# Down projections of two SwiGLU blocks by a seven-product scheme

## Chip, cores and metric

The kernel runs on one core of one Trainium2 chip. The metric is the device time of one execution in microseconds (us).

## What is computed

One inference step of a one-layer decoder, in float32, for 1024 prompt tokens and 8 sample tokens (1032 rows in all, `D_MODEL` = 1024, `D_FF` = 2816). The reference, cut to what matters here:

```python
def swiglu(x, w_gate, w_up, w_down):
    return (jax.nn.silu(x @ w_gate) * (x @ w_up)) @ w_down

h = x + 0.5 * swiglu(rmsnorm(x, ffn1_norm), ffn1_w_gate, ffn1_w_up, ffn1_w_down)
p = rmsnorm(h, mix_norm) @ w_in
...                      # an S5 state-space group and a short convolution on p
h = h + jnp.concatenate([s_out, c_out], axis=-1) @ w_out
h = h + 0.5 * swiglu(rmsnorm(h, ffn2_norm), ffn2_w_gate, ffn2_w_up, ffn2_w_down)
```

The change concerns `@ w_down` of both feed-forward blocks (FFN).

## The kernel before

**Precision.** Each product of two float32 tiles is three matmuls (`product3`, L1004 to L1006): high part by high part, high by low, low by high. ScalarE copies a raw tile to its rounded high part (`U_hi`, `DQH`, `HH`) and VectorE or GpSimd subtracts it from the raw tile for the low part (`U_lo`, `DQ_lo`, `HL`). The tokens stand along the columns in three blocks of 344. I call the three matmuls of one 128x128 weight tile by 344 columns a **beat**.

**Pairs and passes.** The 22 blocks of 128 hidden channels of an FFN are taken two at a time, a pair. The first FFN takes its first four blocks in another way and then 9 pairs, the second FFN 11 pairs. A pair has two passes: g0 makes the gate, g1 the up projection. After the first pair of an FFN, each pass is 11 products of four beats, 44 beats, in the order V1a, V1b, M1, M2, M6, M5, M7, V2a, M3, M4, V2b (`ORDER`). This is already a Strassen-Winograd scheme for the gate and up projections, with weights mixed by GpSimd (`make`: S1 to S4, each waiting until PE has done with the slot).

**Down projection.** It lags by one pair: in pass g0 of pair p, PE mixes in the 24 tiles of pair p-1 (`TILE_AFTER`: one tile after every 1.6 product beats, from beat 5 on). A tile is one output block of 128 channels by 344 tokens, summed over the pair's two channel blocks: two beats. The tiles alternate between two PSUM banks (`bank_down`), and VectorE adds each to the residual `HT` (`pair_add`, L2329). Tile n waits for the addition of tile n-2 (`pair_free`). The weights of a pair come in four quarters of 256 output columns. The last pair of each FFN has its 24 tiles after the passes.

**VectorE's queue** is written out by hand in `ffn_passes` and runs strictly in order: the additions of a product's four beats come first, then what belongs to that product: combinations of partial sums from PSUM (`c11`, `c22`, `c12`), gate times up (`mul`, `mul_sum`), low parts of weights (`unit_lo`, `quarter_lo`) and of h (`h_lo2`). GpSimd makes S1 to S4 and the low parts of A21, A22 and S4 of the next pass, each as soon as PE or ScalarE allows.

## Time and profile before

| what | value |
|---|---|
| median of 3 runs | 1815.75 us (1815.69 to 1816.22) |
| the profiled execution | 1815.54 us, its span 1813.7 us |
| granted TensorE clock, mean | 0.998 |
| busy: PE | 1795.7 us (99%) |
| busy: DVE (VectorE) | 1030.8 us (57%) |
| busy: POOL (GpSimd) | 639.2 us (35%) |
| busy: ACT (ScalarE) | 597.6 us (33%) |

The span runs from the first to the last instruction on the core. PE's busy time counts a pipelined matmul until its result is written, so consecutive rows overlap; the pace is read from the starts. SP (SyncE) issues most transfers.

### The profile page before, as it was taken

The page shows a single profiled execution, that of the slowest core. Times are in us where ns is not written, and L with a number is a line of the kernel's source. Part 1 is how long each engine was busy: PE and PEld are TensorE (multiplying, and loading weights), DVE is VectorE, ACT ScalarE, POOL GpSimd, SP SyncE. Part 2 cuts the span into 40 slices and gives each one's busy share as a digit, 9 for nine tenths or more (in the row PEclk, how much of TensorE's full clock was granted, in tenths as well). Part 3 has the DMA queues.
Part 4 walks back from the last instruction along what each step waited for, and adds up shares of the span by engine and source line. Part 5 has one row for each costly group of instructions (what it writes and reads, how often), then busy time and mean ns, then how long its engine had stood idle before and what let it go on. Part 6 is the DMA issues. An engine that isn't in the chain of part 4 may idle for free.

```text
span 1813.7 us, 30511 instructions
## 1 busy us (share of the span) xinstructions
PE 1795.7 (99%) x12169; PEld 1783.0 (98%) x12169; DVE 1030.8 (57%) x1726; ACT 597.6 (33%) x1155; POOL 639.2 (35%) x669
## 2 busy tenths in 40 slices
PE   8999999999999999999999999999999999999998
PEld 7999999999999999999999999999999999999998
DVE  6658755554554554823774768555455455544546
ACT  7411322232323233532112455223233323323324
POOL 2687232332333222203994221233233322323321
PEclk9999999999999999999999999999999999999999
DMA  6132111112111111455114501111212111111112
GB/s 171 36 128 101 46 41 53 53 41 60 41 59 48 47 53 39 143 127 123 47 41 125 154 14 53 53 53 43 62 37 60 47 47 53 47 53 48 53 48 94
DMA packets 162494, 119.68 MB, mean 66 GB/s; under 512 B 10242, under 2 KB 156226, under 8 KB 161844
## 3 DMA queue, kind: packets, MB, share of 16 engines
q1 hardware_dynamic: 157012, 110.36, 20.7%
q0 software_dynamic: 864, 5.28, 0.9%
q10 hardware_dynamic: 4480, 2.10, 0.5%
q8 instruction: 99, 1.62, 0.4%
q14 instruction: 39, 0.32, 0.1%
HBM read 102.01 MB, written 15.72 MB: 65 GB/s over the span
## 4 chain that ended last, share of the span: by engine, by line
PE 96%; DVE 2%; ACT 1%; issue 0%; POOL 0%; DVEq 0%; POOLq 0%
PE bank_pair L1004 21%; PE bank_pair L1006 21%; PE bank_pair L1005 21%; PE bank_down L1004 10%; PE bank_down L1006 10%; PE bank_down L1005 10%; DVE HT L2104 1%; DVE XL L2127 1%; PE bank_pair L1387 0%; PE bank_pair L1360 0%; PE bank_pair L1480 0%; PE bank_pair L1379 0%; PE bank_pair L1112 0%; DVE S L2121 0%; PE bank_down L1154 0%
## 5 line engine op out<-in xcount | busy, mean ns | idle before, releaser
L2329 DVE SCALAR_TENSOR_TENSOR HT<-bank_down,HT 128x344 f32<-128x344 f32 (+2 forms) x480 | 246.3, 515 | 369.1 <-PE bank_down L1006 367.1
L1004 PE MATMUL bank_down<-HH,DQH 128*128 128x344 f32 (+2 forms) x924 | 296.0, 320 | 0.0
L1005 PE MATMUL bank_down<-HL,DQH 128*128 128x344 f32 (+2 forms) x924 | 295.0, 319 | 0.0
L1004 PE MATMUL bank_pair<-XHM,U_hi 128*128 128x344 f32 x720 | 230.5, 320 | 1.9 <-issue 1.7
L1006 PE MATMUL bank_pair<-XHM,U_lo 128*128 128x344 f32 x720 | 229.8, 319 | 0.0
L1005 PE MATMUL bank_pair<-XLM,U_hi 128*128 128x344 f32 x720 | 229.5, 319 | 0.0
L2898 POOL TENSOR_TENSOR U_raw<-AST 128x512 f32<-128x512 f32 x36 | 55.1, 1531 | 433.4 <-PE bank_pair L1006 397.4
L1006 PE MATMUL bank_down<-HH,DQ_lo 128*128 128x344 f32 (+2 forms) x624 | 199.7, 320 | 0.0
L1004 PE MATMUL bank_pair<-XH,U_hi 128*128 128x344 f32 x608 | 194.3, 320 | 0.0
L1006 PE MATMUL bank_pair<-XH,U_lo 128*128 128x344 f32 x608 | 194.1, 319 | 0.0
L1005 PE MATMUL bank_pair<-XL,U_hi 128*128 128x344 f32 x608 | 194.0, 319 | 0.0
L1004 PE MATMUL bank_pair<-XH,WH 128*128 128x344 f32 x576 | 186.7, 324 | 5.1 <-DVE XL L2127 4.9
L1544 ACT ACTIVATE U_hi<-U_raw 128x512 fp32r<-128x512 f32 x224 | 138.9, 623 | 159.1 <-POOL U_raw L2898 131.6
L2916 POOL TENSOR_TENSOR U_lo<-AST,U_hi 128x512 fp32r<-128x512 f32 x74 | 106.6, 1443 | 228.5 <-ACT U_hi L1544 228.5
L1006 PE MATMUL bank_pair<-XH,WL 128*128 128x344 f32 x576 | 184.2, 320 | 0.0
L1005 PE MATMUL bank_pair<-XL,WH 128*128 128x344 f32 x576 | 184.2, 320 | 0.0
L1004 PEld LDWEIGHTS bank_down<-HH,DQH 128*128 128x128 f32 x924 | 173.7, 188 | 0.2
L1005 PEld LDWEIGHTS bank_down<-HL,DQH 128*128 128x128 f32 x924 | 173.6, 188 | 0.1
L2316 DVE TENSOR_TENSOR U_lo<-U_raw,U_hi 128x512 fp32r<-128x512 f32 x186 | 155.1, 857 | 0.0
L1005 PE MATMUL bank_pair<-XLX,U_hi 128*128 128x344 f32 x448 | 143.3, 320 | 0.0
L1006 PE MATMUL bank_pair<-XHX,U_lo 128*128 128x344 f32 x448 | 143.2, 320 | 0.0
L1004 PE MATMUL bank_pair<-XHX,U_hi 128*128 128x344 f32 x448 | 142.8, 319 | 0.0
(335 smaller groups left out, 3983.8 us busy)
## 6 DMA issues: line engine op xcount, KB each, us to landing
DQ_raw<-in_ffn_w_down SPq DMA_DIRECT2D x52, 256.0 KB, 2.8
U_raw<-in_ffn_w_gate SPq DMA_DIRECT2D x40, 256.0 KB, 3.0
AST<-in_ffn_w_gate SPq DMA_DIRECT2D x40, 256.0 KB, 3.0
U_raw<-in_ffn_w_up SPq DMA_DIRECT2D x40, 256.0 KB, 2.9
AST<-in_ffn_w_up SPq DMA_DIRECT2D x40, 256.0 KB, 3.0
RAW<-in_w_in SPq DMA_DIRECT2D x16, 512.0 KB, 4.5
DQR<-in_ffn_w_down SPq DMA_DIRECT2D x25, 256.0 KB, 2.8
X<-in_x_prompt SPq DMA_DIRECT2D x8, 512.0 KB, 9.0
```

Source lines behind the costliest of these rows:

```text
L1004: pe.matmul(out, wh, xh, start=first, stop=False, skip_group_check=onto)
L1005: pe.matmul(out, wh, xl, start=False, stop=False, skip_group_check=onto)
L1006: return pe.matmul(out, wl, xh, start=False, stop=last, skip_group_check=onto)
L1544: act.activation(UH[slot][:, :], src[:, :], ACT.Copy).then_inc(u_hi, 1)
L2104: ins = dve.tensor_tensor(ht, tile, ht, ALU.add)
L2127: dve.tensor_tensor(XL[:, c, cols(tb)], ring(i), f(XH[:, c, cols(tb)]), ALU.subtract).then_inc(xn_low, 1)
L2316: dve.tensor_tensor(UL[slot][:, :], raw[:, :], f(UH[slot][:, :]), ALU.subtract).then_inc(unit_ready[slot], 1)
L2329: dve.scalar_tensor_tensor(ht, DB[at % 2][:, 0:rows.stop - rows.start], 0.5, ht, ALU.mult, ALU.add).then_inc(pair_free, 1)
L2898: ins = pool.tensor_tensor(UR[S1][:, :], AST[0][:, :], AST[1][:, :], ALU.add)
L2916: pool.tensor_tensor(UL[slot][:, :], raw[:, :], UH[slot][:, :].bitcast(F32), ALU.subtract).then_inc(unit_ready[slot], 1)
```

## The change

For 18 of the 20 pairs (all but the last of each FFN) the tiles of two of the three token blocks are computed by the seven-product scheme, one quarter at a time. A quarter holds a 2x2 arrangement of weight tiles, the pair's h a 2x2 arrangement of blocks over two token blocks. `DOWN_STEPS` lists nine steps of a quarter: seven of one beat, and two of two beats for the third token block as before. Three steps go on top of what is already in their bank (`True`). Each step's bank is added to one output tile, so there are 36 additions a pair instead of 24, and step n still waits for the addition of step n-2. The steps are mixed into pass g0 after beats 9 to 42 (`STEP_AFTER`), about one after each beat.

VectorE makes the mixed weights of a quarter (`mix_quarter`: four instructions of 128 columns, two of which wait for an earlier one), ScalarE their high part (`sums_hi`), VectorE their low part (`sums_lo`, 512 columns). VectorE mixes h (`mix_h`: T1 to T4, 344 columns each), ScalarE makes 9 high parts of h instead of 6, VectorE 9 low parts instead of 6. The low parts of S2 and S3 of the next pair are moved from the end of g1 to the start of g0. Additions stand in the queue in the places that `STEP_AFTER` gives; `mix_quarter` stands right behind additions 8, 17 and 26 of a g0, `quarter_lows` (two subtractions of 512 columns) behind additions 12, 21 and 30. The small table `CBT` moves into space of the new tiles, and some semaphores are merged.

```diff
+DOWN_STEPS = [((("W", A11, B11),), False, (0, 1)), ((("S", S1, T1),), False, (1, 2)),
+              ((("S", S2, T2),), True, (0, 2)), ((("S", S4, B22),), True, (0, 2)),
+              ((("S", S3, T3),), True, (1, 2)), ((("W", A12, B21),), False, (0, 1)),
+              ((("W", A22, T4),), True, (1, 1)), ((("W", A11, B13), ("W", A12, B23)), False, (0, 0)),
+              ((("W", A21, B13), ("W", A22, B23)), False, (1, 0))]
+STEPS = 4 * len(DOWN_STEPS)
+STEP_AFTER = [9 + 34 * n // STEPS for n in range(STEPS)]
+MIX_BEHIND = [len(DOWN_STEPS) * (q + 1) - 1 for q in range(3)]
+LOWS_BEHIND = [n + 4 for n in MIX_BEHIND]
+BLOCK_OF = {B13: (0, 0), B11: (0, 1), B21: (1, 1), B22: (1, 2), B23: (1, 0)}
+FORMS = [B13, B11, T1, T3, B22, B21, T4, T2, B23]
+PLAIN_FORMS = [B13, B11, T1, T3, B22, B23, B21, T4, T2]
+MIXED = [T3, T1, T2, T4]
+PLAIN_MIXED = [T1, T3, T2, T4]
...
                 elif n >= 3:
-                    sp.wait_ge(pair_full, 6 * (n - 2))
+                    sp.wait_ge(pair_full, quarter_end(n - 3))
...
+            def pair_step(p, n):
+                q, s = divmod(n, len(DOWN_STEPS))
+                parts, onto, _ = DOWN_STEPS[s]
+                k = 4 * p + q
+                pe.wait_ge(dq_ready, k + 1)
+                at = step_base(p) + n
+                out = bank_of(at)[:, 0:TW]
+                for x, (where, unit, form) in enumerate(parts):
+                    if where == "S":
+                        pe.wait_ge(ds_ready, mixed_quarters(k) + 1)
+                    pe.wait_ge(h_split, form_base(p) + forms_of(p).index(form) + 1)
+                    hi, lo = down_part(k, where, unit)
+                    last = product3(out, hi, lo, h_hi_of(p, form), h_lo_of(p, form), x == 0 and not onto,
+                                    x == len(parts) - 1, onto)
+                last.then_inc(pair_full, 1)
...
+            def mix_quarter(n):
+                dve.wait_ge(dq_in[QUARTERS[n]], quarter_loads(n))
+                if n >= 2:
+                    dve.wait_ge(pair_full, quarter_end(n - 2))
+                w = quarter(n)[2][:, :].rearrange("p (k m n) -> p k m n", k=2, m=2)
+                s, done = SR[n % 2], 4 * mixed_quarters(n)
+                dve.tensor_tensor(s[:, S1 - S1, :], w[:, 0, 1], w[:, 1, 1], ALU.add).then_inc(dq_mixed, 1)
+                dve.tensor_tensor(s[:, S3 - S1, :], w[:, 0, 0], w[:, 0, 1], ALU.subtract).then_inc(dq_mixed, 1)
+                dve.wait_ge(dq_mixed, done + 1)
+                dve.tensor_tensor(s[:, S2 - S1, :], s[:, S1 - S1, :], w[:, 0, 0], ALU.subtract).then_inc(dq_mixed, 1)
+                dve.wait_ge(dq_mixed, done + 3)
+                dve.tensor_tensor(s[:, S4 - S1, :], w[:, 1, 0], s[:, S2 - S1, :], ALU.subtract).then_inc(dq_mixed, 1)
+
+            def sums_lo(n):
+                dve.wait_ge(ds_hi, mixed_quarters(n) + 1)
+                dve.tensor_tensor(SL[n % 2][:, :, :], SR[n % 2][:, :, :], f(SH[n % 2][:, :, :]), ALU.subtract
+                                  ).then_inc(ds_ready, 1)
+
+            def quarter_lows(n):
+                if n // 4 not in LAST_PAIR:
+                    sums_lo(n)
+                quarter_lo(n)
+
+            def step_add(p, n):
+                q, s = divmod(n, len(DOWN_STEPS))
+                _, onto, (m, tb) = DOWN_STEPS[s]
+                at = step_base(p) + n
+                dve.wait_ge(pair_full, at + 1)
+                if DOWN_STEPS[s - 1][2] == (m, tb):
+                    dve.wait_ge(pair_free, at)
+                ht = HT[:, 2 * q + m, block_cols(ffn_of(p), tb)]
+                dve.scalar_tensor_tensor(ht, DB[at % 2][:, 0:TW], 0.5, ht, ALU.mult, ALU.add).then_inc(pair_free, 1)
...
+            def mix_h(p, form):
+                e = ffn_of(p)
+                b11, b21, b22 = (h_raw_of(p, x) for x in (B11, B21, B22))
+                b12 = (gated if p in PAIR0 else hidden)(e, (0, 2))
+                raws = 6 * p + 1
+                if form == T1:
+                    dve.wait_ge(h_raw, raws + max(blocks_of(p).index(x) for x in ((0, 1), (0, 2))))
+                    x, y = b12, b11
+                elif form == T3:
+                    dve.wait_ge(h_raw, raws + max(blocks_of(p).index(x) for x in ((1, 2), (0, 2))))
+                    x, y = b22, b12
+                elif form == T2:
+                    dve.wait_ge(h_mixed, mixed_count(p, T1))
+                    dve.wait_ge(h_raw, raws + blocks_of(p).index((1, 2)))
+                    x, y = b22, h_raw_of(p, T1)
+                else:
+                    dve.wait_ge(h_mixed, mixed_count(p, T2))
+                    dve.wait_ge(h_raw, raws + blocks_of(p).index((1, 1)))
+                    x, y = b21, h_raw_of(p, T2)
+                dve.tensor_tensor(h_raw_of(p, form), x, y, ALU.subtract).then_inc(h_mixed, 1)
...
+                            for n in range(STEPS):
+                                if 4 * i <= STEP_AFTER[n] < 4 * i + 4:
+                                    step_add(p - 1, n)
+                                    if n in MIX_BEHIND:
+                                        k = 4 * p - 2 + MIX_BEHIND.index(n)
+                                        if k // 4 not in LAST_PAIR:
+                                            mix_quarter(k)
+                                    if n in LOWS_BEHIND:
+                                        quarter_lows(4 * p - 2 + LOWS_BEHIND.index(n))
+                            if name == "V1b":
+                                unit_lo(t, S2)
+                            if name == "M1":
                                 unit_lo(t, S3)
...
                                 c12(t)
                                 unit_lo(t + 1, S3)
-                                quarter_lo(4 * p)
                             if name == "M4":
                                 unit_lo(t + 1, S2)
                                 unit_lo(t + 1, A12)
                             if name == "V2b":
-                                quarter_lo(4 * p + 1)
+                                if p in LAST_PAIR:
+                                    quarter_lo(4 * p + 1)
...
                         else:
+                            if name == "V1a" and p not in LAST_PAIR:
+                                mix_quarter(4 * p + 1)
                             if name == "V1b":
                                 mul(t, "V1b", "v", (0, 0))
                             if name == "M2":
                                 h_lo2(p, 0)
+                                if p not in LAST_PAIR:
+                                    quarter_lows(4 * p + 1)
                             if name == "M2":
                                 c11(t)
                                 mul_sum(t, "C11", (0, 1))
                             if name == "M7":
                                 c22(t)
                                 mul_sum(t, "C22", (1, 2))
+                            if p not in LAST_PAIR:
+                                if name == "V2a":
+                                    unit_lo(t + 1, S1)
+                                    unit_lo(t + 1, A11)
+                                if name == "M3":
+                                    c12(t)
+                                    mul_sum(t, "C12", (0, 2))
+                                    mix_h(p, T3)
+                                    mix_h(p, T1)
+                                    h_lo2(p, 1)
+                                    mix_h(p, T2)
+                                    h_lo2(p, 2)
+                                    unit_lo(t + 1, A12)
+                                if name == "M4":
+                                    mul(t, "M4", "x", (1, 1))
+                                    h_lo2(p, 3)
+                                    mix_h(p, T4)
+                                    h_lo2(p, 4)
+                                    h_lo2(p, 5)
+                                if name == "V2b":
+                                    mul(t, "V2b", "y", (1, 0))
+                                    h_lo2(p, 6)
+                                    h_lo2(p, 7)
+                                    h_lo2(p, 8)
+                                continue
...
                         copy_sum(t, "M1", (0, 1))
                         silu_sum(t, "C11", (0, 1))
                         unit_hi(t + 1, A11)
-                        quarter_hi(4 * p - 1)
+                        sums_hi(4 * p - 2)
                         unit_hi(t + 1, A12)
                         copy_sum(t, "M6", (0, 2))
+                        quarter_hi(4 * p - 1)
                         unit_hi(t + 1, S1)
+                        sums_hi(4 * p - 1)
                         copy_sum(t, "M7", (1, 2))
                         unit_hi(t + 1, S2)
                         silu_sum(t, "C22", (1, 2))
                         unit_hi(t + 1, S3)
                         unit_hi(t + 1, A21)
                         quarter_hi(4 * p)
+                        if p not in LAST_PAIR:
+                            sums_hi(4 * p)
```

## Rows read from the trace of the kernel before

**Rows 1.** The page: busy time of each engine and its instructions.

```profile
PE 1795.7 (99%) x12169; PEld 1783.0 (98%) x12169; DVE 1030.8 (57%) x1726; ACT 597.6 (33%) x1155; POOL 639.2 (35%) x669
```

**Rows 2.** Waits of PE, the longest: us in total, times, longest.

```profile
PE bank_pair L1004 <- DVE XL L2127: 4.9, 3, 3.2
```

**Rows 3.** Busy time by stage, passes of both FFNs: us, PE, PEld, DVE, ACT, POOL.

```profile
190.00:725.00 535.00, 535.00 (x3403) 534.98 (x3402) 284.22 (x470) 163.00 (x317) 154.58 (x110) 1.00 0.16 48
...
1100.00:1780.00 680.00, 680.00 (x4325) 679.95 (x4324) 366.36 (x603) 209.42 (x405) 198.56 (x140) 1.00 0.17 50
```

**Rows 4.** Groups of DVE by form: count, busy us, mean ns, idle before.

```profile
L2329 DVE SCALAR_TENSOR_TENSOR HT<-bank_down,HT 128x344 f32<-128x344 f32 x464 | 238.2, 516 | 361.5 <-PE bank_down L1006 359.5
L2316 DVE TENSOR_TENSOR U_lo<-U_raw,U_hi 128x512 fp32r<-128x512 f32 x186 | 155.1, 857 | 0.0
L2363 DVE TENSOR_TENSOR HL<-HR,HH 128x344 fp32r<-128x344 f32 x108 | 72.5, 672 | 12.4 <-ACT HH L1763 12.2
...
L2329 DVE SCALAR_TENSOR_TENSOR HT<-bank_down,HT 128x256 f32<-128x256 f32 x8 | 3.3, 418 | 1.7 <-PE bank_down L1006 1.6
```

**Rows 5.** Timeline of DVE, one pair: start, us, instruction, idle before.

```profile
300.07 0.52 DVE L2329 SCALAR_TENSOR_TENSOR HT<-bank_down,HT 128x344 f32<-128x344 f32 x1 [1.37 <-PE bank_down L1006]
300.51 0.51 DVE L2336 TENSOR_TENSOR T<-bank_pair,T 128x344 f32<-128x344 f32 x1
...
309.44 1.31 DVE L2316 TENSOR_TENSOR U_lo<-U_raw,U_hi 128x512 fp32r<-128x512 f32 x1
...
319.96 0.52 DVE L2351 TENSOR_TENSOR HR<-bank_pair,S 128x344 f32<-128x344 f32 x1 [0.93 <-PE bank_pair L1006]
...
332.82 2.38 DVE L2316 TENSOR_TENSOR U_lo<-U_raw,U_hi 128x512 fp32r<-128x512 f32 x2
335.13 1.59 DVE L2363 TENSOR_TENSOR HL<-HR,HH 128x344 fp32r<-128x344 f32 x1
336.65 0.50 DVE L2336 TENSOR_TENSOR HR<-bank_pair,HR 128x344 f32<-128x344 f32 x1
337.18 0.52 DVE L2357 TENSOR_TENSOR HR<-HR,S 128x344 f32<-128x344 f32 x1
...
340.57 0.69 DVE L2316 TENSOR_TENSOR U_lo<-U_raw,U_hi 128x512 fp32r<-128x512 f32 x1
341.17 0.51 DVE L2363 TENSOR_TENSOR HL<-HR,HH 128x344 fp32r<-128x344 f32 x1
341.60 0.99 DVE L2329 SCALAR_TENSOR_TENSOR HT<-bank_down,HT 128x344 f32<-128x344 f32 x2
...
384.14 0.52 DVE L2351 TENSOR_TENSOR HR<-bank_pair,S 128x344 f32<-128x344 f32 x1 [0.93 <-PE bank_pair L1006]
```

**Rows 6.** Timeline of POOL, the same pair.

```profile
307.66 1.29 POOL L2908 TENSOR_TENSOR U_raw<-U_raw 128x512 f32<-128x512 f32 x1 [7.18 <-PE bank_pair L1006]
308.91 1.30 POOL L2916 TENSOR_TENSOR U_lo<-AST,U_hi 128x512 fp32r<-128x512 f32 x1
...
333.15 1.50 POOL L2908 TENSOR_TENSOR U_raw<-U_raw 128x512 f32<-128x512 f32 x1 [1.65 <-PE bank_pair L1006]
334.61 1.74 POOL L2916 TENSOR_TENSOR U_lo<-AST,U_hi 128x512 fp32r<-128x512 f32 x1
341.36 1.48 POOL L2916 TENSOR_TENSOR U_lo<-AST,U_hi 128x512 fp32r<-128x512 f32 x1 [5.01 <-ACT U_hi L1544]
```

**Rows 7.** Timeline of PE: the last matmul before the addition at 300.07.

```profile
299.72 0.32 PE L1006 MATMUL bank_down<-HH,DQ_lo 128*128 128x344 f32 x1
```

**Rows 8.** Critical chain where PE did wait for an addition: start, us.

```profile
963.81 0.51 DVE HT L2104
...
964.37 0.42 PE bank_down L1004
```

**Rows 9.** Timeline of ACT, end of a g1: the high part of A22.

```profile
340.66 0.62 ACT L1544 ACTIVATE U_hi<-AST 128x512 fp32r<-128x512 f32 x1
```

**Rows 10.** The page, DMA issues: count, KB each, us to landing.

```profile
DQ_raw<-in_ffn_w_down SPq DMA_DIRECT2D x52, 256.0 KB, 2.8
```

More of the change, by code:

```diff
@@ L230, in copy_count, with steps_of, step_base, quarter_end @@
     return earlier(e, 0, len(COPIES)) + len(COPIES) * (n - 2) + COPIES.index(name) + 1
+DOWN_STEPS = [((("W", A11, B11),), False, (0, 1)), ((("S", S1, T1),), False, (1, 2)),
[12 more added lines that the diff above has]
+PLAIN_MIXED = [T1, T3, T2, T4]
+def steps_of(p):
+    return TILES if p in LAST_PAIR else STEPS
+def step_base(p):
+    return sum(steps_of(i) for i in range(p))
+def quarter_end(n):
+    p, q = divmod(n, 4)
+    return step_base(p + 1) if p in LAST_PAIR else step_base(p) + len(DOWN_STEPS) * (q + 1)
+def mixed_quarters(n):
+    return n - sum(4 for p in LAST_PAIR if n // 4 > p)
+def forms_of(p):
+    return blocks_of(p) if p in LAST_PAIR else PLAIN_FORMS if p in PAIR0 else FORMS
+def form_base(p):
+    return sum(len(forms_of(i)) for i in range(p))
+def mixed_count(p, form):
+    order = PLAIN_MIXED if p in PAIR0 else MIXED
+    return len(MIXED) * sum(i not in LAST_PAIR for i in range(p)) + order.index(form) + 1
 def silu_count(p, block):
@@ L289 @@
 XU_ORDER = [T1, T3, T2, T4]
-TILE_AFTER = [5 + 38 * n // TILES for n in range(TILES)]
 ORDINARY_AFTER = [3 + 34 * n // TILES for n in range(TILES)]
@@ L310, in hybrid_trunk @@
         HT = sb("HT", [P, DC, NT])
+        XTH = [sb(f"XTH{n}", [P, TW], F32R) for n in range(3)]
+        XTL, XTR = [None] * 3, [None] * 3
+        st = ExitStack()
+        CBT = sb("CBT", [P, WC, 2 * DEC], F32, st)
+        st.close()
+        for n in range(2):
+            st = ExitStack()
+            XTL[n] = sb(f"XTL{n}", [P, TW], F32R, st)
+            st.close()
+            XTR[n] = sb(f"XTR{n}", [P, TW])
+        SH, SL, SR = [None] * 2, [None] * 2, [None] * 2
+        for n in range(2):
+            SH[n] = sb(f"SH{n}", [P, 4, P], F32R)
+            st = ExitStack()
+            SL[n] = sb(f"SL{n}", [P, 4, P], F32R, st)
+            st.close()
+            SR[n] = sb(f"SR{n}", [P, 4, P])
         st = ExitStack()
@@ L334, in hybrid_trunk @@
         BG = sb("BG", [P, WC])
-        CBT = sb("CBT", [P, WC, 2 * DEC])
         VOUT = sb("VOUT", [P, WC, 16])
@@ L2436, in ffn_passes @@
                                 mul_sum(t, "C12", (0, 2))
-                                if more:
-                                    unit_lo(t + 1, A12)
                             if name == "M4":
```

243 lines of the change are left out of this document (149 added, 94 removed).

## The prediction

> **What bounds the kernel.** I read the page's busy times first, then the waits of PE, then the stages, then the timelines of one pair. PE is busy for 99% of the span [rows 1], and the longest sum of waits of PE in the whole run is 4.9 us, at a norm [rows 2]. In the passes of the two FFNs PE has no idle time at all: 535.00 of 535 us and 680.00 of 680 us, while DVE is busy for 53 to 54% [rows 3]. So fewer matmuls gain in full, as long as nobody else makes PE wait.
>
> The pace of PE comes from one period: the same instruction stands at 319.96 and 384.14 [rows 5], 64.18 us apart. In a pair PE has 2 x 132 matmuls of products and 24 x 6 of tiles, 408, so one takes 0.1573 us and a beat (three) 0.472 us. A g0 of 92 beats is 43.4 us, a g1 of 44 beats 20.8 us.
>
> **What is removed.** A quarter has 6 tiles x 2 = 12 beats, afterwards 7 + 2 x 2 = 11. 18 pairs x 4 quarters x 3 matmuls = 216 matmuls, x 0.1573 = 34.0 us; 1.89 us a pair. If all else hid, the profiled execution of 1815.54 us would become 1781.6. This is the gain term. I sum against 1815.54, which is 0.2 us from the median of the runs, so the result needs no correction.
>
> **What is added, by size.** DVE starts the next instruction before the last has ended. An addition costs 0.44 us of the queue (300.07 to 300.51), a 344-column subtraction 0.43 (341.17 to 341.60), a 512-column one 0.60 (340.57 to 341.17), one that waits for its predecessor 0.53 (336.65 to 337.18) [rows 5]. No row has 128 columns from SBUF. From 256 and 344 columns, 418 and 516 ns [rows 4], the slope is 1.1 ns a column, so 128 columns last 0.28 us; issued two freely and two after a wait, `mix_quarter` costs 0.9 us. Bounds: 4 x 0.14 = 0.55 us (columns alone), 4 x 0.418 = 1.7 us (the 256-column row each time); I take 0.9, the sum by the slope. A pair adds 12 additions (5.3 us), 4 mixes of weights (3.6), 4 `sums_lo` (2.4), 4 `mix_h` and 3 `h_lo2` (3.0): 14.3 us on DVE in a pair of now 62.3 us, where DVE was busy 34 (53% of 64.18). DVE still has room on average. So the price is not its load but where it is late.
>
> The Trainium skill, VectorE: DVE Perf Modes, in the section on the TRN2 errata, speaks against this change: each SBUF-source instruction pays a fixed latency, so one should tile to 512 elements or more. Its tensor_tensor formula, (N+151)/0.96, makes 0.29 us of 128 columns where the slope of the rows makes 0.28; by it `mix_quarter` would be 0.04 us longer.
>
> **The new deadline.** After the last matmul of a tile starts at 299.72 [rows 7], its stream ends 0.16 later, and the addition starts at 300.07 [rows 5], 0.19 us after that. Where PE really waited, the addition started at 963.81, lasted 0.51, PE started 0.05 later and its first matmul took 0.42 instead of 0.32 [rows 7, 8]. So an addition must start 0.67 us before PE's next use of that bank, or PE loses the difference. Before, a tile is two beats and 1.6 product beats separate tiles, so from the end of tile n to the start of n+2 are 5.2 beats, 2.4 us. After, steps of one beat with one beat between make it 3 beats, 1.42 us: the addition must start within 0.75 us. Work of DVE placed behind addition n holds up addition n+1, whose deadline is 5 beats - 0.67 = 1.69 us after the end of step n.
>
> **Stalls within g0**, counted from the end of the step in question:
> - `quarter_lows` behind additions 12, 21, 30: 0.19 + 0.44 + 2 x 0.60 = 1.83 us, deadline 1.69: 0.15 us each.
> - `mix_quarter` behind 8 and 26: 0.19 + 0.44 + 0.9 = 1.53, in time by 0.16. Behind 17, steps 18 and 19 both stand at beat 26, so the deadline is 4 beats - 0.67 = 1.22: 0.3 us.
> - Behind addition 28 come `c12` and the low part of S3: 0.19 + 0.44 + 0.43 + 0.60 = 1.66, just in time. But GpSimd starts S4 when M3 is done and the low part of A21 behind it (307.66, 308.91), and the 512-column subtraction of DVE requested at 309.44 took 1.31 instead of 0.69: it ended 0.54 after GpSimd's second one (310.21) [rows 5, 6]. Instructions with one operand in PSUM are not held up: 516 ns on average over 464 [rows 4]. In the new order the subtraction is requested 0.07 to 0.1 us after GpSimd's second instruction starts and runs only after its 1.3 us: 1.1 us of stall; if it comes 0.1 us sooner it gets in between, and then `sums_lo` is held instead, 0.4 us.
> Sum: 1.2 to 1.9 us a pair.
>
> The Trainium skill, SBUF: State Buffer, "Who interferes with whom", has this as an exclusive lock: a VectorE instruction with two SBUF inputs against a GpSimd one that reads SBUF, decided by issue order. The trace agrees with 1.31 against 0.69 us.
>
> **Stall at the pair's boundary.** The pass g1 seen in rows 5 starts at 319.96 - 0.19 - 8 beats = 316.0 and ends at 336.8; M3 ends at 333.0, and GpSimd holds 333.15 to 334.65 and, behind DVE, to 336.35 [rows 6]; DVE's `h_lo2` asked at 335.13 and took 1.59 [rows 5]. In the new order DVE reaches `c12` at 333.2 and has behind it 16 instructions of 0.43 us (`mul_sum`, four `mix_h`, eight `h_lo2`, two `mul`, `c12` itself) and two of 0.60 (low parts of A12 and S2): 8.1 us, 341.3 at best. Two blocks hit it: `mul_sum` waits for S4 (0.7 us), T3 for A21 (1.3 us). That gives A12 ready at 338.9, where V1b of the next pass wants it at 336.8 + 4 beats = 338.7, and the addition of step 0 at 343.4. PE wants step 2 after 13 beats, at 342.9, so the addition should start at 342.2. Stall 1.0 to 1.2 us. A third block is open: ScalarE's high part of A22 (0.62 us, [rows 9]) now comes after `h_lo2`'s partner for B23, near 342.5, so GpSimd's A22 (341.36 before) asks 0.1 us before DVE asks for S2, and takes another 1.2 us: 2.2 us of stall. Between the ends I take the middle, 1.6, since 0.1 us in a chain of 18 instructions decides it.
>
> **Sum.** Boundary 1.6 us x 18 (16 between such passes; the two first pairs have the same tail) and g0 1.55 us x 18: 28.8 + 27.9 = 56.7 us. Less for the plain first passes, where the trace gives me no such count (I take 3 us off): 54. 1815.5 - 34.0 + 54 = 1835.5. Ends: 18 x (1.0 + 1.2) = 40 gives 1821, 18 x (2.2 + 1.9) = 74 gives 1855.
>
> **What hides.** ScalarE gets 4 copies of 512 and 3 of 344 columns a pair, some 4 us in 62, at 33% load [rows 1]; cover gone, c22 would be late by 0.5 us. SP: `load_quarter` waits for step 8 (beat 16) instead of tile 5 (beat 12), and for 25, 33, 42 instead of 22, 31, 41; behind it stand the transfers of A12, A21 and A22 of the next passes and their GpSimd sums. A landing takes 2.8 us [rows 10] and the first user of a quarter, `mix_quarter`, comes over 9 us behind, so nothing; A22 of the pass after next has half a pass. PE's extra waits pass in order with long-past events. `CBT` and the semaphores: nothing, the same transfers and one copy.
>
> **Rivals.**
> 1. *The stalls cost less than the beats* (the other side). Place: the boundary and S3. If DVE gets the port between S4 and A21 each time, the boundary loses 0 to 0.5 and g0 0.3 to 0.7: some 1 us a pair, 1815.5 - 34 + 18 = 1799. It decides at 1.89 us of stall a pair. For it: my small stalls are differences of 0.15 us; against it: 309.44 and 335.13 are both blocked, in every pair looked at.
> 2. *All hidden*: 1782. For it: DVE's 57%; against it: the deadline of 0.75 us against blocks of 1.2 us and more already in `quarter_lows`.
> 3. *Blocks everywhere*: late DVE instructions meet further GpSimd ones and `mix_quarter` costs 1.7: 0.8 us more at three places, 2.4 x 18 = 43 over the likeliest, 1879.
> 4. *Stalls cancel the gain*: 1.7 to 2.1 us a pair, 1815.
>
> **Chances.** Likeliest 0.52 (1835; its own range 1821 to 1855), rival 1 0.27, rival 2 0.07, rival 4 0.07, rival 3 0.07. Faster by over 0.2% (about what a measurement of this kernel can tell) 0.35, same 0.07, slower 0.58. Range 1790 to 1858: it leaves out rival 2, most of rival 3 and a little of rival 1.
>
> **What would show it.** Right: PE waits in the passes on additions into `HT` (DVE) and on the low part of A12, 2 to 4 us a pair; 36 additions a pair; the first addition of a g0 in an unbroken row of DVE; an `U_lo` of over 1.2 us before addition 29; matmuls 216 fewer at the same 0.157 us. Wrong: PE without waits in the passes; a subtraction of DVE that starts between two of GpSimd each time; a beat of another length.

## The result, and the profile after

The changed kernel takes 1847.16 us (median of 4 runs, 1846.53 to 1847.44) against 1815.83 us (1815.69 to 1816.22) for the kernel before: a ratio of 1.0172, 95% interval 1.0154 to 1.0189. It is 31.3 us slower; the prediction was 1835 us, in a range of 1790 to 1858. The profiled execution took 1847.25 us, with a span of 1845.4 us.

The page, busy time of each engine (against [rows 1]):

```profile
PE 1792.8 (97%) x11953; PEld 1751.7 (95%) x11953; DVE 1274.1 (69%) x2428; ACT 655.0 (35%) x1281; POOL 624.0 (34%) x669
```

PE has the 216 matmuls less, and yet it ends 31 us later: it is busy for 97% of the span, not 99%. The list of PE's waits (us in total, times, longest), against the row of 4.9 us that led it before [rows 2]:

```profile
PE bank_down L1110 <- issue: 21.8, 34, 0.9
PE bank_down L1110 <- DVE HT L2512: 8.4, 2, 4.3
PE bank_pair L1110 <- DVE XL L2285: 4.3, 2, 3.2
```

The third row is the old one, at a norm. The first two are new and stand at `bank_down`, in the steps. "issue" in the first means that the view names nobody whom PE waited for. That these are waits for VectorE too is read from the timelines, below at 448.69, and tested in the experiments. The busy time by stage (columns as in [rows 3]), for the passes of the first FFN:

```profile
190.00:735.00 545.00, 529.42 (x3278) 516.83 (x3277) 388.98 (x775) 184.86 (x367) 148.71 (x110) 0.99 0.15 46
```

15.6 us of PE idle, where there was none. PE's list is short of the truth, since a late matmul also costs behind the wait; so I added up all of PE's distances from start to start beyond 0.157 us in the passes: 29.6 us in the first FFN, 35.1 in the second, 64.7 in all. 1815.5 - 34.0 + 64.7 = 1846.2, against 1847.25 measured. The account closes to 1 us, and what has to be explained is 64.7 us of stalls where I had 54.

**One pair.** The same instruction (`mul` of V1b) stands at 393.42 and 458.77: 65.35 us. 132 beats x 3 matmuls x 0.1573 would be 62.29, so a pair has 3.06 us of stalls. In the timeline of PE they are, with the 0.07 to 0.11 us that the second matmul behind each wait loses: 0.23 at V1b (low part of A12), 0.63 at step 2 (addition 0), 0.16 behind addition 12, 0.36 behind 17, 0.17 behind 21, 1.12 at step 31 (the low part of S3), 0.36 behind 30. The stretch of DVE around S3, and GpSimd beside it (timeline: start, us):

```profile
380.58 0.51 DVE L2548 TENSOR_TENSOR S<-bank_pair,S 128x344 f32<-128x344 f32 x1
381.00 1.81 DVE L2474 TENSOR_TENSOR U_lo<-U_raw,U_hi 128x512 fp32r<-128x512 f32 x1
382.73 1.12 DVE L2512 SCALAR_TENSOR_TENSOR HT<-bank_down,HT 128x344 f32<-128x344 f32 x2
```

```profile
379.72 1.30 POOL L3155 TENSOR_TENSOR U_raw<-U_raw 128x512 f32<-128x512 f32 x1 [7.76 <-PE bank_pair L1112]
380.97 1.29 POOL L3163 TENSOR_TENSOR U_lo<-AST,U_hi 128x512 fp32r<-128x512 f32 x1
```

DVE may ask for the low part of S3 at 381.00, 0.03 us after GpSimd's second instruction began, and the subtraction of 0.69 us takes 1.81, to 0.55 behind GpSimd's end. The `c12` in front of it (380.58, one operand in PSUM) is not held. Addition 29 waits behind it, and PE for addition 29. In the next pair it is the same to 0.02 us (446.35, 1.82): there addition 29 starts at 448.09 and ends at 448.61, and PE, whose matmul before started at 447.49, goes on at 448.69:

```profile
448.69 0.40 PE L1110 MATMUL bank_down<-XTH,SH 128*128 128x344 f32 x1 [0.88 <-issue]
```

In all 18 pairs that have such a pass the subtraction is asked for 0.01 to 0.04 us behind GpSimd's start and takes 1.79 to 1.82 us. The Trainium skill, SBUF — State Buffer, "Who interferes with whom", calls the port pair that VectorE and GpSimd share an exclusive lock. By that rule, the trace agrees, with 1.81 us where 0.69 is the length.

**The first pair of each FFN** looks otherwise. DVE's queue at the end of the plain pass, and PE:

```profile
213.03 0.51 DVE L2574 TENSOR_TENSOR HL<-T,HH 128x344 fp32r<-128x344 f32 x1
213.46 3.11 DVE L2574 TENSOR_TENSOR XTL<-XTR,XTH 128x344 fp32r<-128x344 f32 x2
216.49 1.75 DVE L2474 TENSOR_TENSOR U_lo<-U_raw,U_hi 128x512 fp32r<-128x512 f32 x1
218.16 0.93 DVE L2512 SCALAR_TENSOR_TENSOR HT<-bank_down,HT 128x344 f32<-128x344 f32 x2
```

```profile
213.40 2.79 POOL L3163 TENSOR_TENSOR U_lo<-AST,U_hi 128x512 fp32r<-128x512 f32 x2 [13.83 <-ACT U_hi L1670]
216.16 1.53 POOL L3163 TENSOR_TENSOR U_lo<-U_raw,U_hi 128x512 fp32r<-128x512 f32 x1
```

```profile
218.76 0.62 PE L1110 MATMUL bank_down<-XTH,SH 128*128 128x344 f32 x1 [4.05 <-DVE HT L2512]
219.19 0.49 PE L1111 MATMUL bank_down<-XTL,SH 128*128 128x344 f32 x1
219.47 0.49 PE L1112 MATMUL bank_down<-XTH,SL 128*128 128x344 f32 x1
...
223.49 0.49 PE L1111 MATMUL bank_pair<-XL,U_hi 128*128 128x344 f32 x1
223.78 0.41 PE L1112 MATMUL bank_pair<-XH,U_lo 128*128 128x344 f32 x1
```

Three instructions of DVE in a row are held by three of GpSimd (213.40 to 217.7), and PE gets to the step that waits for addition 0 4.2 us late. PE waits 4.05 us, and the matmuls behind that wait start every 0.287 us in place of 0.157 and take 0.49 in place of 0.32: the granted clock is at its lower level, 1.2 GHz, until 223.8. By window (us, PE busy, PEld, DVE, ACT, POOL, then the granted clock):

```profile
214.00:219.00 5.00, 0.95 (x6) 0.69 (x5) 5.00 (x5) 0.83 (x2) 3.69 (x3) 0.81 0.36 105
219.00:224.00 5.00, 5.00 (x18) 5.00 (x19) 2.23 (x5) 0.46 (x1) 0.00 (x0) 0.50 0.18 52
224.00:235.00 11.00, 11.00 (x70) 10.81 (x70) 7.41 (x17) 3.02 (x6) 0.35 (x1) 1.00 0.17 50
```

In the busy column the second window looks perfect, 5.00 of 5.00; only the clock and the 18 matmuls, not 32, tell the loss. Wait and slow stretch cost 6.8 us there and 6.1 in the second FFN, where PE waited 4.30 us at 1159.23: 12.9 us. The three blocks of GpSimd, and two subtractions of VectorE held by them, stood in the same place in the trace of before (DVE, then POOL), but without the two low parts `XTL` behind them in the queue:

```profile
210.48 1.62 DVE L2363 TENSOR_TENSOR HL<-T,HH 128x344 fp32r<-128x344 f32 x1
212.01 1.77 DVE L2316 TENSOR_TENSOR U_lo<-U_raw,U_hi 128x512 fp32r<-128x512 f32 x1
```

```profile
210.19 3.05 POOL L2916 TENSOR_TENSOR U_lo<-AST,U_hi 128x512 fp32r<-128x512 f32 x2 [11.63 <-ACT U_hi L1544]
213.20 1.75 POOL L2916 TENSOR_TENSOR U_lo<-U_raw,U_hi 128x512 fp32r<-128x512 f32 x1
```

### The profile page after: what moved, and what is told of

Its sections match the earlier page's. It is cut to its first block, busy times and chain, and to the rows that moved or that the text cites. A ratio compares the mean times of both kernels' runs of the same rounds, so it can differ in the third digit from the quotient of the medians.

```text
span 1845.4 us, 31589 instructions
## 1 busy us (share of the span) xinstructions
PE 1792.8 (97%) x11953; PEld 1751.7 (95%) x11953; DVE 1274.1 (69%) x2428; ACT 655.0 (35%) x1281; POOL 624.0 (34%) x669
## 4 chain that ended last, share of the span: by engine, by line
PE 92%; DVE 5%; issue 2%; ACT 1%; DMA 0%; DVEq 0%
PE bank_pair L1110 20%; PE bank_pair L1111 19%; PE bank_pair L1112 19%; PE bank_down L1110 11%; PE bank_down L1112 9%; PE bank_down L1111 9%; DVE HT L2262 1%; DVE XL L2285 1%; DVE XLX L2586 0%; PE bank_pair L1513 0%; PE bank_pair L1486 0%; PE bank_pair L1606 0%; PE bank_pair L1505 0%; DVE XTL L2574 0%; PE bank_pair L1218 0%
## 5 line engine op out<-in xcount | busy, mean ns | idle before, releaser
L2512 DVE SCALAR_TENSOR_TENSOR HT<-bank_down,HT 128x344 f32<-128x344 f32 x648 | 325.1, 513 | 166.1 <-PE bank_down L1112 163.1
L3145 POOL TENSOR_TENSOR U_raw<-AST 128x512 f32<-128x512 f32 x36 | 47.3, 1313 | 381.5 <-PE bank_pair L1112 344.2
L1110 PE MATMUL bank_down<-HH,DQH 128*128 128x344 f32 (+2 forms) x492 | 158.0, 321 | 0.0
L1111 PE MATMUL bank_down<-HL,DQH 128*128 128x344 f32 (+2 forms) x492 | 157.1, 319 | 0.0
L2474 DVE TENSOR_TENSOR U_lo<-U_raw,U_hi 128x512 fp32r<-128x512 f32 x186 | 145.5, 806 | 0.0
L1110 PEld LDWEIGHTS bank_pair<-XHM,U_hi 128*128 128x128 f32 x720 | 135.4, 188 | 4.8 <-DVE U_lo L2474 2.3
L1111 PEld LDWEIGHTS bank_pair<-XLM,U_hi 128*128 128x128 f32 x720 | 135.6, 188 | 0.0
L1112 PEld LDWEIGHTS bank_pair<-XHM,U_lo 128*128 128x128 f32 x720 | 135.5, 188 | 0.0
```

Of the source, the lines that this page charges most:

```text
L1110: pe.matmul(out, wh, xh, start=first, stop=False, skip_group_check=onto)
L1111: pe.matmul(out, wh, xl, start=False, stop=False, skip_group_check=onto)
L1112: return pe.matmul(out, wl, xh, start=False, stop=last, skip_group_check=onto)
L2474: dve.tensor_tensor(UL[slot][:, :], raw[:, :], f(UH[slot][:, :]), ALU.subtract).then_inc(unit_ready[slot], 1)
L2512: dve.scalar_tensor_tensor(ht, DB[at % 2][:, 0:TW], 0.5, ht, ALU.mult, ALU.add).then_inc(pair_free, 1)
L3145: ins = pool.tensor_tensor(UR[S1][:, :], AST[0][:, :], AST[1][:, :], ALU.add)
```

## Experiments

My theory was: VectorE costs PE time only where an instruction of it is late in front of an addition whose deadline is near, and the large cases are VectorE instructions held by GpSimd's. Rivals: VectorE's added work sets the pace; the stalls only move when one cause is taken away; in the first pairs, the clock falls for a reason of its own.

### 1. The low part of S3 out of the way

```diff
                             if name == "M3":
                                 c12(t)
-                                unit_lo(t + 1, S3)
...
                             if name == "V2b":
+                                unit_lo(t + 1, S3)
```

> Against the changed kernel's 1847.2 us. One edit: in g0, VectorE's low part of S3 no longer stands between additions 28 and 29, where GpSimd's low part of A21 holds it, but behind the last addition of the pass. Theory (a late VectorE instruction in front of a deadline of 0.7 us): the 1.12 us wait of PE at step 31 goes, and the 0.36 us one behind addition 30 shrinks to 0.16, 18 times: 18 x 1.1 to 1.3 = 20 to 24 us less, 1823 to 1827 us. Rival (VectorE's total work sets the pace): its work is the same, so 1847 us. Second rival (the wait only moves, to the unit S3 in the next pass or to the next addition): 1840 to 1847.

Measured: 1823.44 us (1822.51 to 1824.51), ratio to the kernel before 1.0042 (1.0027 to 1.0057), 23.7 us less than the changed kernel. In the timeline of PE both waits, 1.12 and 0.36 us, became one of 0.15. Moving one instruction, with all work the same, gives back 1.3 us a pair: the rival of load is out for this stall, and so is the one of a stall that moves.

### 2. The low part of S2 behind the first additions

```diff
-                            if name == "V1b":
-                                unit_lo(t, S2)
                             if name == "M1":
-                                unit_lo(t, S3)
+                                unit_lo(t, S2)
                             if name == "M2":
+                                unit_lo(t, S3)
                                 c11(t)
```

> Against the changed kernel's 1847.2 us. One edit: in g0, VectorE's low parts of S2 and S3 move one product on, so that the low part of S2 no longer stands in front of addition 0. Theory: the 0.63 us wait of PE for addition 0 goes in 16 pairs (10 us); in the first pair of each FFN, where that subtraction took 1.75 us in front of addition 0, the wait of over 4 us shrinks by 1.7 us each: 10 to 14 us less, 1833 to 1837 us. Rival (the total work sets the pace, or S2 itself is needed at once): 1845 to 1849 us.

Measured: 1831.49 us (1829.84 to 1832.77), ratio 1.0086 (1.0071 to 1.0101), 15.7 us less, 1.7 more than the upper bound of what I expected. The wait for addition 0 is gone in the pairs (V1b keeps its 0.23), and that of the first pair falls from 4.05 to 2.37 us. The clock still falls behind it: matmuls of 0.49 us. In the second FFN the wait falls from 4.30 to 2.63 us, and there the clock stays up (granted clock 1.00 from 1150.3 to 1155):

```profile
1150.35 0.40 PE L1110 MATMUL bank_down<-XTH,SH 128*128 128x344 f32 x1 [2.63 <-DVE HT L2512]
```

The two first pairs lose 4.1 and 2.9 us instead of 6.8 and 6.1. With 16 x 0.63 us in the other pairs that is 16 us, so what I had left out is the time that the slow stretches give back.

### 3. GpSimd's low part of A21 made short

This kernel leaves out 504 of the block's 512 columns, so its output is not the reference's; it shows only what the length of that instruction costs.

```diff
-                pool.tensor_tensor(UL[slot][:, :], raw[:, :], UH[slot][:, :].bitcast(F32), ALU.subtract
+                w = 8 if k == A21 and stage(t)[1] > 2 else 512
+                pool.tensor_tensor(UL[slot][:, 0:w], raw[:, 0:w], UH[slot][:, 0:w].bitcast(F32), ALU.subtract
                                    ).then_inc(unit_ready[slot], 1)
```

> GpSimd's low part of A21 computes only 8 of its 512 columns in the passes of the pairs, so the output is not the reference's. VectorE's and PE's instructions are all the same. Theory (VectorE's instructions with two operands in SBUF are held by GpSimd's): in g0 the low part of S3 gets in at once, which takes away the 1.12 us wait and some 0.2 of the 0.36 us behind addition 30; in g1 the mix T3 gains 0.7 to 1.0 us and with it the boundary (0.86 us): 18 x 1.3 + 16 x 0.7 = 35 us less, 1810 to 1820 us. Rival (VectorE is late by its own queue, and the long durations are of no weight): 1843 to 1848 us.

Measured: 1813.33 us (1812.55 to 1814.97), ratio 0.9987 (0.9978 to 0.9996), 33.8 us less. DVE and GpSimd in the place of S3 now (one timeline of all engines, the others left out):

```profile
439.10 0.51 DVE L2548 TENSOR_TENSOR S<-bank_pair,S 128x344 f32<-128x344 f32 x1
...
439.51 0.20 POOL L3164 TENSOR_TENSOR U_lo<-AST,U_hi 128x8 fp32r<-128x8 f32 x1
...
439.53 0.73 DVE L2474 TENSOR_TENSOR U_lo<-U_raw,U_hi 128x512 fp32r<-128x512 f32 x1
```

DVE's subtraction is asked for 0.02 us after GpSimd's as before, and takes 0.73 us where it took 1.81. No instruction of DVE or PE was changed: more than half of the 64.7 us hangs on one GpSimd instruction of 1.3 us a pass. A pair is left with 0.16 + 0.36 + 0.15 + 0.36 us, all within g0; the waits at V1b and addition 0 are gone too, so the boundary had room enough but for this one block. The 0.2 us that I expected to go behind addition 30 did not go. Addition 29 (440.18) comes behind `c12` and the low part of S3 even when nothing holds them, in time for PE, but addition 30 goes onto the same tile of `HT`, waits for it and starts 0.60 us behind it, and the low parts of the quarter stand behind addition 30. In 1, where the low part of S3 is out of the place, 0.16 us is left.

### 4. More work for VectorE, in its idle time

```diff
                                 mul_sum(t, "C11", (0, 1))
+                                for i in range(12 if p not in LAST_PAIR else 0):
+                                    x = f(h_hi_of(p, B13))[:, 0:48]
+                                    dve.wait_ge(lri_done, count[0])
+                                    dve.tensor_tensor(EX[:, :], x, x, ALU.subtract).then_inc(lri_done, 1)
+                                    count[0] += 1
```

> Against the changed kernel's 1847.2 us. VectorE gets 12 more small subtractions in each pair, one after the other, in the 5.2 us in which it is idle in g1 behind the product of C11; their result goes to a place that nobody reads. They add some 3 us of VectorE's time a pair, 54 us in all. Theory (VectorE costs PE time only where it is late before a deadline): 1846 to 1849 us. Rival (its load sets the pace): 20 to 54 us more, 1867 to 1901 us.

Measured: 1846.36 us (1846.13 to 1847.33), ratio 1.0168 (1.0154 to 1.0181), no change. The twelve stand in one row of DVE, and the idle time there fell from 5.17 to 2.38 us:

```profile
397.45 2.87 DVE L2648 TENSOR_TENSOR EX<-HH 128x48 f32<-128x48 f32 x12
402.70 0.52 DVE L2549 TENSOR_TENSOR HR<-bank_pair,HR 128x344 f32<-128x344 f32 x1 [2.38 <-ACT HR L1884]
```

There are 192 of them, in 16 pairs and not in the 18 that the expectation counts, since the first pair of each FFN has its g1 outside this loop. DVE's busy time from 190 to 735 rose from 389.0 to 405.6 us, PE's stayed at 529.5; over the whole run DVE's rose from 1274.1 to 1310.8. 36.7 us of work more cost nothing in this place, where being 0.03 us behind GpSimd at S3 cost 1.1 each time.

### 5. The first pair of each FFN alone

```diff
-PLAIN_FORMS = [B13, B11, T1, T3, B22, B23, B21, T4, T2]
+PLAIN_FORMS = [B13, B11, T1, T3, B22, B23, T2, B21, T4]
...
                                     step_add(p - 1, n)
+                                    if t == FIRST[e] + 2 and n < 2:
+                                        h_lo2(p - 1, 7 + n)
...
             mix_h(0, T4)
+            h_lo2(0, 6)
             x_unit_lo(0, T4)
-            h_lo2(0, 6)
-            h_lo2(0, 7)
-            h_lo2(0, 8)
```

The same in the second FFN, and the low part of S2 in M1 in these two passes only.

> Against the changed kernel's 1847.2 us. Only the first pair of each FFN is touched: VectorE's low parts of B21 and T4 come behind additions 0 and 1, and that of S2 behind the additions of M1, not in front of addition 0. In the changed kernel PE waits 4.2 and 4.5 us for addition 0 there, and then issues matmuls every 0.287 us in place of 0.157 for 5 and some 3.5 us. Theory: the wait and the low clock behind it go together, 6 us for each FFN: 10 to 13 us less, 1834 to 1837 us. Rival (the clock falls there for another reason): only the waits go, 8 to 9 us less, 1838 to 1839 us. Second rival (the additions are late for GpSimd, whatever stands in front): under 3 us less.

Measured: 1835.81 us (1835.66 to 1836.21), ratio 1.0110 (1.0093 to 1.0127), 11.4 us less. In the first FFN the stalls of the first pair fell from 6.8 to 1.1 us, by 5.7, which twice is the gain; the stretch behind it kept its clock (window, us, PE, PEld, DVE, ACT, POOL, granted clock):

```profile
213.00:218.00 5.00, 4.66 (x29) 4.21 (x28) 4.62 (x8) 1.40 (x4) 4.62 (x3) 1.00 0.28 78
218.00:223.00 5.00, 4.84 (x32) 4.59 (x31) 3.21 (x8) 0.58 (x2) 0.00 (x0) 1.00 0.28 83
```

The gain is more than the two waits (8.4 us): the slow stretch was theirs.

### 6 and 7. Splitting the low parts, and the mix behind another addition

```diff
-MIX_BEHIND = [len(DOWN_STEPS) * (q + 1) - 1 for q in range(3)]
-LOWS_BEHIND = [n + 4 for n in MIX_BEHIND]
+MIX_BEHIND = [8, 19, 26]
+LOWS_BEHIND = [12, 23, 30]
...
-                                        quarter_lows(4 * p - 2 + LOWS_BEHIND.index(n))
+                                        k = 4 * p - 2 + LOWS_BEHIND.index(n)
+                                        if k // 4 not in LAST_PAIR:
+                                            sums_lo(k)
+                                    if n - 1 in LOWS_BEHIND:
+                                        quarter_lo(4 * p - 2 + LOWS_BEHIND.index(n - 1))
```

> Against the changed kernel's 1847.2 us. In g0, the two low parts of a quarter (sums_lo, quarter_lo) stand behind two additions, one each, not both behind one; and the mix of a quarter stands behind addition 19, not 17, with its low parts behind 23 and 24. Theory (1.69 us less the work behind the addition): the waits of 0.16 behind 12, 0.36 behind 17 and 0.17 behind 21 go, that behind 30 falls from 0.36 to under 0.1: 0.9 to 1.0 us in each of 18 pairs, 16 to 18 us less, 1829 to 1832 us. Rival (each late instruction only moves to the next addition, since the queue has no slack): under 5 us less, 1842 to 1847 us.

Measured: 1860.46 us (1860.10 to 1861.05), ratio 1.0245 (1.0229 to 1.0261): 13.3 us more, where I had said 16 to 18 less. The waits behind 12, 21 and 30 are gone as forecast, but behind the moved mix stand two of 0.97 and 0.68 us. DVE, and GpSimd beside it:

```profile
437.43 0.28 DVE L2487 TENSOR_TENSOR SR<-DQ_raw 128x128 f32<-128x128 f32 x1
437.62 1.38 DVE L2488 TENSOR_TENSOR SR<-DQ_raw 128x128 f32<-128x128 f32 x1
438.93 0.28 DVE L2490 TENSOR_TENSOR SR<-SR,DQ_raw 128x128 f32<-128x128 f32 x1
439.24 0.29 DVE L2492 TENSOR_TENSOR SR<-DQ_raw,SR 128x128 f32<-128x128 f32 x1
439.45 0.51 DVE L2512 SCALAR_TENSOR_TENSOR HT<-bank_down,HT 128x344 f32<-128x344 f32 x1
```

```profile
437.52 1.34 POOL L3155 TENSOR_TENSOR U_raw<-U_raw,AST 128x512 f32<-128x512 f32 x1 [2.44 <-PE bank_pair L1112]
```

I had counted the mix by its length, 0.9 us, and not looked at what GpSimd does in its new place. A 128-column instruction of 0.28 us is held as long as one of 512. With the mix back behind addition 17 and only the low parts split:

> Against the changed kernel's 1847.2 us. As the run before with split low parts, but the mix of a quarter stays behind addition 17 and its low parts behind 21 and 22. In that run the waits behind 12, 21 and 30 were gone, and a new pair of waits of 0.97 and 0.67 us stood behind the moved mix, whose second instruction took 1.38 us where GpSimd's sum for S2 began. Theory (only the moved mix did harm, by the exclusive use of the memory by GpSimd): the waits of 0.16, 0.17 and some 0.3 us go in 18 pairs, that behind 17 stays at 0.36: 11 to 13 us less, 1834 to 1837 us. Rival (the splitting itself does harm): 1847 to 1860 us.

Measured: 1835.91 us (1835.63 to 1836.89), ratio 1.0112 (1.0097 to 1.0128), 11.3 us less. Splitting is good, the place of the mix was the harm.

### 8 and 9. All moves together

The moves of 1, 2, 5 and 6, and in g1 the low part of A12 in front of the mixes of h:

```diff
                                     mul_sum(t, "C12", (0, 2))
+                                    unit_lo(t + 1, A12)
                                     mix_h(p, T3)
...
                                     h_lo2(p, 2)
-                                    unit_lo(t + 1, A12)
```

First with the mix behind addition 19:

> All moves together: the low parts of S3 and S2 late, the low parts of a quarter split, the mix behind addition 19, the low part of A12 in front of the mixes of h in g1, and the new tail of the plain passes. No work is left out or added against the changed kernel. Theory (nearly all of the 34 us of matmuls comes free once VectorE is in time): 1815.5 - 34.0 = 1781.6, with 0 to 0.1 us left in each of 18 pairs and 1.1 us in each first pair: 1783 to 1788 us. Rival (what is taken away comes back at other additions): 1795 to 1810 us. Second rival (a floor of PE's own, as the additions' 1.42 us apart): over 1800 us.

Measured: 1817.99 us (1817.45 to 1818.73), ratio 1.0010 (1.0002 to 1.0019): 1.6 us of waits behind the mix, as in 6. Its expectation was written without the result of 6. Then with the mix behind 17:

> All moves together, with the mix of a quarter back behind addition 17. With it behind 19 the whole took 1818.0 us and a pair had waits of 0.26 us (addition 0) and 1.63 us (the moved mix). Theory: the 1.63 become 0.36: 18 x 1.27 = 23 us less, 1793 to 1797 us, below the kernel before. Rival (what is taken away there comes back at the next additions): 1808 to 1818 us.

Measured: 1794.79 us (1794.59 to 1795.21), ratio 0.9885 (0.9871 to 0.9900). This version beats both kernels, by 21 us and by 52, and has every instruction of the changed one. The page and the passes of the first FFN:

```profile
PE 1771.0 (99%) x11953; PEld 1748.5 (98%) x11953; DVE 1263.3 (70%) x2428; ACT 656.8 (37%) x1281; POOL 619.6 (35%) x669
```

```profile
190.00:725.00 535.00, 533.43 (x3452) 528.26 (x3451) 393.99 (x794) 194.86 (x383) 150.91 (x115) 1.00 0.17 50
```

DVE has the same load as after the change, 70%, and PE is back at 99%. The stalls of the passes add up to 12.5 us: 1781.6 + 12.5 = 1794.1, against 1794.6 of the profiled execution. A pair keeps 0.27 us at addition 0 and 0.35 behind 17.

### 10 and 11. Even steps

```diff
-STEP_AFTER = [9 + 34 * n // STEPS for n in range(STEPS)]
+STEP_AFTER = [min(9 + n, 43) for n in range(STEPS)]
```

> Against the changed kernel's 1847.2 us. Only the places of the steps among the products: each of the steps 0 to 34 stands behind a product beat of its own and 35 behind the last, where the changed kernel has steps 0 and 1, and 18 and 19, together. Theory (deadline of 5 beats less 0.67 us, not 4, for the additions there): 0.47 of the 0.71 us at addition 0 goes in 18 pairs and the 0.36 us behind 17: 13 to 15 us less, 1832 to 1835 us. Rival: steps 1 to 18 now come 0.47 us later against GpSimd's sums, so that the last part of the mix behind 17 meets GpSimd's sum for S2 (which began 1.1 us after the mix began) and is held by it: 0.4 to 1.3 us more in each pair, 1840 to 1858 us.

Measured: 1908.02 us (1905.52 to 1910.55), ratio 1.0509 (1.0493 to 1.0524): 60.9 us more. The rival was right in kind, but I had it in one place and it is in two, with a queue in a worse order beside it, and the time lies outside both ranges. Steps 1 to 18 come one product beat later, steps 19 to 34 two, and steps that were in front of the work of a product group in VectorE's queue now stand behind it. Against GpSimd that is more than the 0.47 us of a beat: the mix behind 17 began 1.51 us before GpSimd's sum for S2 (434.51 and 436.02; the expectation has 1.1) and now 0.09 before it (445.31 and 445.40), the one behind 26 began 2.30 us before the low part of A21 (444.03 and 446.33) and now 0.10 behind it. A pair has waits of 0.99 and 0.68 us behind 17 (the mix held by GpSimd's sum for S2), 0.68 where two low parts of units follow one addition after those of a quarter, 1.95 behind 26, and 1.36 behind 30, where four low parts now stand in one row. The one behind 26, in VectorE's and GpSimd's timelines:

```profile
456.84 0.52 DVE L2512 SCALAR_TENSOR_TENSOR HT<-bank_down,HT 128x344 f32<-128x344 f32 x1 [0.91 <-PE bank_down L1112]
457.27 1.33 DVE L2487 TENSOR_TENSOR SR<-DQR 128x128 f32<-128x128 f32 x1
...
459.25 0.51 DVE L2548 TENSOR_TENSOR S<-bank_pair,S 128x344 f32<-128x344 f32 x1
459.68 0.68 DVE L2474 TENSOR_TENSOR U_lo<-U_raw,U_hi 128x512 fp32r<-128x512 f32 x1
460.28 0.93 DVE L2512 SCALAR_TENSOR_TENSOR HT<-bank_down,HT 128x344 f32<-128x344 f32 x2
```

```profile
457.17 1.29 POOL L3163 TENSOR_TENSOR U_lo<-AST,U_hi 128x512 fp32r<-128x512 f32 x1
```

The mix, asked for 0.1 us after GpSimd's low part of A21 began, is held for 1.05 us, and then `c12` and the low part of S3 follow before an addition gets its turn. The same steps with all moves, and the mix behind addition 16 (waiting for the five steps that read the mixed weights, not for nine):

> All moves, even steps, and the mix of a quarter behind addition 16, which waits for the five steps of the quarter before that read the mixed weights, not for all nine. Behind 16 PE has a step of two beats, so the deadline is 0.5 us away by the timeline, and the mix ends before GpSimd's sum for S2 begins. Theory (nothing but lateness costs here): 1781.6 us with 0 to 0.2 us a pair and under 1 us in each first pair, 1782 to 1787 us. Rival (GpSimd's sum for S1 and S3 meets the mix): 0.5 us and more a pair, 1790 to 1800 us.

Measured: 1837.46 us (1836.79 to 1837.78), ratio 1.0119 (1.0102 to 1.0136). Both expected ranges were missed, the nearer by 37 us. In its timeline of PE a pair has waits of 0.84, 1.36 and 0.76 us. The mix behind 16 is not held; the middle wait comes from the one behind 26, which starts at 440.84, 0.11 us behind GpSimd's low part of A21, and takes 1.34 us for its first instruction, as in 10. The other two are waits for an addition that has a low part of a quarter and two of units in one row in front of it (435.35 to 437.15 and 445.98 to 447.78, 1.80 us each).

### 12. The last two waits

Against the version of 9: the low part of h for B23 behind addition 0 of the next pass, and the mix halved, two instructions behind addition 16 and two behind 17; the mixes wait for the first five steps of the quarter before, as in 11.

```diff
+                                    if t > FIRST[e] + 2 and n == 0:
+                                        h_lo2(p - 1, 8)
+                                    if n == 16:
+                                        mix_quarter(4 * p - 1, (0,))
                                     if n in MIX_BEHIND:
...
-                                            mix_quarter(k)
+                                            mix_quarter(k, (1,) if n == 17 else (0, 1))
```

> The kernel of all moves with the mix behind addition 17 (1794.8 us) had 0.27 us of waits at addition 0 and 0.35 us behind the mix left in each pair. Two moves more: the last low part of h (B23) comes behind addition 0, and the mix is halved, its first two instructions behind addition 16 and the other two behind 17. Theory (an addition must start 0.67 us before PE's next use of its bank): 0.19 + 0.44 + 0.5 = 1.13 us is inside the 1.22 us behind 17, the first half is held by GpSimd's sum for S3 in an idle stretch, and both waits go: 18 x 0.62 = 11 us less, 1783 to 1786 us. Rival (the first half is held so long that addition 17 is late, or GpSimd's low part of A21, now 0.4 us nearer, holds a subtraction behind addition 0): 0 to 6 us less or more, 1789 to 1800 us.

Measured: 1797.74 us (1797.17 to 1798.54), ratio 0.9899 (0.9882 to 0.9916), 3 us more than the version of 9. Both waits are gone; one of 0.83 us at step 3 is new:

```profile
403.57 0.52 DVE L2519 SCALAR_TENSOR_TENSOR HT<-bank_down,HT 128x344 f32<-128x344 f32 x1
404.00 1.48 DVE L2581 TENSOR_TENSOR HL<-HR,HH 128x344 fp32r<-128x344 f32 x1
405.40 0.93 DVE L2519 SCALAR_TENSOR_TENSOR HT<-bank_down,HT 128x344 f32<-128x344 f32 x2
```

```profile
403.82 1.28 POOL L3174 TENSOR_TENSOR U_lo<-AST,U_hi 128x512 fp32r<-128x512 f32 x1 [6.37 <-ACT U_hi L1670]
```

The moved instruction is asked for 0.2 us after GpSimd's low part begins, which is what the expectation had as its rival. The halved mix did what it should. That half alone, on the version of 9, would by these numbers give some 18 x 0.35 = 6 us more; it was not run.

## Why the prediction was right, and where its sizes were off

- **The gain term, 34.0 us**: right. 216 matmuls fewer, and 1815.5 - 34.0 plus the stalls read from the trace gives the profiled time to 1 us, twice (after the change, and for the version of 9).
- **Cost is lateness, not load**: right, shown by 4 (36.7 us of work for nothing) and 9 (the same load, 52 us less).
- **The deadline of 0.67 us**: right. Behind 12, 17 and 21 I had 0.15, 0.3 and 0.15 us; measured 0.16, 0.36, 0.17. `mix_quarter` took 0.93 us of the queue where I had 0.9, with 0.28 to 0.29 us for 128 columns. Behind addition 30 I had 0.15 and it was 0.36: I counted it from an addition in time, and it waits for the late 29, onto whose tile it goes (experiments 3 and 1).
- **S3 held by A21**: right, 1.12 us where I had 1.1, and shown as the cause by 1 and 3. I took 1.55 us for g0, the middle to the milder outcome; it was 2.17, the worse one and a little more. 18 x 0.6 = 11 us too little.
- **The boundary, 1.6 us a pair**: over-sized. The third block did not come: the low part of S2 (415.92) got in before GpSimd's A22 was served (415.85, but 1.89 us long). Measured: 0.23 at V1b and 0.63 at addition 0, 0.86, as against 1.0 to 1.2 without that block. The other two were there: `mul_sum` took 1.16 us (407.17) beside S4 and T3 1.49 (408.37) beside A21 instead of 0.51, so they cost 0.65 and 0.98 us where I had 0.7 and 1.3. 16 x 0.74 = 12 us too much. Shown by 3: without the block by A21 nothing of it is left.
- **The first pairs**: the step of the prediction that failed is "Less for the plain first passes, where the trace gives me no such count (I take 3 us off)". With their share of the boundary, 3.2 us, that left nothing for them; they cost 12.9 us. I gave the queue's tail of the plain pass no count of its own, though its instructions and GpSimd's were all in the old trace and the diff; and a price of PE's clock was in no term of the sum.

Taken in sum: 11 too little, 12 too much, and 12.9 us left out. Some 20 us were forecast and 31 measured, and the difference is the first pairs; the other two errors cancel, which was luck. The signs to look for came true: 3.06 us of stalls in a pair (2 to 4 were named), 216 matmuls fewer, the same 0.157 us, and the `U_lo` of 1.8 us before addition 29.

**The rivals.** Rival 1 (the port between S4 and A21) was refuted: at S3 it was lost in all 18 pairs. It was near, though, 0.03 us of 1.3. Rival 2, all hidden, is what the version of 9 comes within 13 us of; not the change's work but its order stood against it. Rival 3 did not come: `mix_quarter` took 0.93 us, not 1.7. Nor did rival 4: the stalls are 3.6 us for each of the 18 pairs on average, where 1.89 would have cancelled the gain.

## What to carry to other kernels

Work that an engine has room for on average costs what it is late by; put down for each added instruction which deadline stands behind it in the queue and what the other engine on the port is doing at that moment, not only its length. An edit that shifts a schedule by one or two beats moves every such meeting at once and can reorder the queue: here it cost 61 us, with no work added. Give the first and last rounds of a loop a count of their own, since they may hold the largest single wait.

## What I had not expected

- After waits of 4.05 and 4.30 us of PE, and of 2.37 us in experiment 2, the matmuls ran at the 1.2 GHz level for 3.4 to 5 us; after one of 2.63 us in the same experiment they did not, and behind the longest wait of a pair in experiment 10, 1.72 us at 460.88, the next took 0.32 us as ever. So the length of a wait alone does not tell here whether the clock falls; what does is open.
- The waits of PE in a pair cost 0.07 to 0.11 us more at the second matmul behind them, so that seven small waits in a pair add half a microsecond that the list of waits doesn't have.
- What a held instruction loses hardly depends on its length: 1.10 us for one of 0.28 us (1.38), 0.97 for one of 0.51 (1.48), 1.12 for one of 0.69 (1.81). They were asked for 0.10, 0.18 and 0.03 us behind GpSimd's start, so the loss follows what is left of GpSimd's 1.3 us. Small instructions are no safer beside GpSimd.
